# First weight unit in halves, odd mixer with q and k first, its probabilities scaled on GpSimd

### Which function is being tuned?

```python
for layer in range(2):
    x = x + 0.5 * swiglu(rms_norm(x, ffn1_norm[layer]), ...)
    h = rms_norm(x, mix_norm[layer])
    x = x + (even_mixer if layer % 2 == 0 else odd_mixer)(h, ...)
    x = x + 0.5 * swiglu(rms_norm(x, ffn2_norm[layer]), ...)
...
def odd_mixer(h, w_qkv, rel_bias, w_out, rows):
    q, k, v = jnp.split(h @ w_qkv, 3, axis=-1)
    ...
    # neighbourhood_attention: scores + relative bias inside a window of 4 rows x 16 columns
    s = jnp.einsum('bchd,bacwhd->bhcaw', q_r, k_win) * scale + bias
    p = jax.nn.softmax(s, axis=-1)
    o = jnp.einsum('bhcaw,bacwhd->bchd', p, v_win)
    return o @ w_out
```

### What does the change do?

The first weight unit is loaded and split in two halves, and the first norm's order on ScalarE and VectorE follows. X is loaded in column halves, behind the identity matrix. The even mixer's second unit is split ahead of the norm's last h_lo. The relative bias is loaded in 4 transfers instead of 64, half of them earlier. The odd mixer projects q and k first and V's halves later, uses four banks for the first pairs' sums, and GpSimd scales its probabilities. VectorE takes h_lo of a pair one step later, in the even mixer too.

```diff
+        def split_hi_start(act, part):
+            f = slice(part * UNIT // 2, (part + 1) * UNIT // 2)
+            if part == 0:
+                act.wait_ge(start_in, 16)
+            else:
+                act.wait_ge(w_landed[0], 16)
+            act.activation(w_hi[0][:, f], raw[0][:, f], ACT.Copy).then_inc((start_hi, w_hi_ready)[part], 1)
+        def split_lo_start(dve, part):
+            f = slice(part * UNIT // 2, (part + 1) * UNIT // 2)
+            dve.wait_ge((start_hi, w_hi_ready)[part], 1)
+            dve.tensor_tensor(w_lo[0][:, f], raw[0][:, f], w_hi[0][:, f].bitcast(F32),
+                              ALU.subtract).then_inc((start_lo, w_lo_ready)[part], 1)
...
@@ scalar
-            n_ffn1_0.act(act)
-            split_hi(act, 0)
+            for part in range(2):
+                n_ffn1_0.act_hi(act, 2 * part)
+                n_ffn1_0.act_hi(act, 2 * part + 1)
+                split_hi_start(act, part)
             split_hi(act, 1)
+            for q in range(4):
+                n_ffn1_0.act_square(act, q)
@@ vector
-            for q in range(4):
-                n_ffn1_0.dve_lo(dve, q)
+            for part in range(2):
+                n_ffn1_0.dve_lo(dve, 2 * part)
+                n_ffn1_0.dve_lo(dve, 2 * part + 1)
+                split_lo_start(dve, part)
+            split_lo(dve, 1)
             n_ffn1_0.dve_rs(dve)
-            split_lo(dve, 0)
-            split_lo(dve, 1)
...
@@ Proj.pe
+                if self.feat_first and n == 0:
+                    feat_unit_first(pe, self.u0, chunk.bank, self.norm)
+                elif isinstance(chunk, Proj.Feat):
+                    feat_unit(pe, self.u0 + n, chunk.bank, ready=ready,
+                              between=self.norm.pe_wide if self.feat_first and n == 1 else None)
...
@@ Attention
-            def dve_scale(self, dve, g):
-                dve.wait_ge(self.inverse, g + 1)
+            def scale(self, eng, g):
+                eng.wait_ge(self.inverse, g + 1)
                 for tb in range(TB):
                     p = p_sb[:, g % 2, tb * S:(tb + 1) * S]
-                    m = dve.tensor_scalar(p, p, rinv[:, g, tb:tb + 1], None, ALU.mult)
+                    m = eng.tensor_scalar(p, p, rinv[:, g, tb:tb + 1], None, ALU.mult)
                 m.then_inc(self.scaled, 1)
+            def pool(self, pool, s):
+                if 2 <= s <= self.n + 1:
+                    self.scale(pool, s - 2)
...
@@ Attention.dve
                     self.dve_inverse(dve, s - 2)
-                    if not self.causal:
-                        self.dve_scale(dve, s - 2)
+                    if not self.causal and not self.by_pool:
+                        self.scale(dve, s - 2)
...
-                pair = self.pair_of(s)
+                pair = self.pair_of(s - 1)
...
-        n_mix_0 = LateNorm(1, first_unit["even_in"] + 1, 16, wides=None, **after_ffn)
+        n_mix_0 = LateNorm(1, first_unit["even_in"] + 1, 16, wides=None, early_split=True, **after_ffn)
...
@@ att_odd
-                            lambda g: bias_flat[:, g], (2, 3), out_step=8,
-                            rows_reversed=True, inputs_free=first_unit["odd_in"] + 12)
+                            lambda g: bias_flat[:, g], (2, 3), out_steps=(9, 10, 11, 13, 15, 17, 19, 21),
+                            out_banks=(4, 5, 6, 7, 4, 5, 4, 5), by_pool=True, rows_reversed=True, inputs_free=first_unit["odd_in"] + 12)
...
-                      [odd_v(0, 0), odd_qk(0, 0, 6, 1), odd_qk(8, 0, 7, 1), odd_qk(0, 1, 6, 2), odd_qk(8, 1, 7, 3),
-                       odd_qk(0, 2, 6, 4), odd_qk(8, 2, 7, 5), odd_v(1, 7), odd_qk(0, 3, 6, 8), odd_qk(8, 3, 7, 8)])
+                      [odd_qk(0, 0, 6, 0), odd_qk(8, 0, 7, 0), odd_qk(0, 1, 6, 1), odd_qk(8, 1, 7, 2), odd_v(0, 4, 0),
+                       odd_qk(0, 2, 6, 3), odd_qk(8, 2, 7, 4), odd_qk(0, 3, 6, 6), odd_qk(8, 3, 7, 7), odd_v(1, 6, (8, 9))])
+        att_odd.values_after[4] = lambda pe: odd_in.wait_read(pe, 10)
...
-        ODD = [("unit", 0), ("unit", 1), ("wide", 0), ("unit", 2), ("unit", 3)]
-        for s in range(8):
-            ODD += [("att", s), ("unit", 4 + s)]
-        ODD += att(8, 16) + [("out", 0)] + att(16, 19) + [("out", 1)] + att(19, 23) + [("out", 2), ("out", 3)]
-
-        ODD_NEEDS = {0: 3, 4: 5, 8: 8, 12: 10}
+        ODD = [("unit", n) for n in range(3)]
+        for s in range(9):
+            ODD += [("att", s), ("unit", 3 + s)]
+        ODD += att(9, 15) + [("out", 0)] + att(15, 19) + [("out", 1)] + att(19, 23) + [("out", 2), ("out", 3)]
+
+        ODD_NEEDS = {0: 2, 4: 4, 5: 5, 8: 7, 12: 9}
```

More of the change, by code:

```diff
@@ L53 @@
 REL_H = 15
+REL_N = 5 * REL_W + GRID_W
 LEVELS = (32, 16, 8, 4, 2, 1)
@@ L213, in build @@
         XN_r = as_f32r("xn_r", "xn_tok", [P, KC, S])
+        rel_rows = rowvec[:, :, :].rearrange("p a n -> p (a n)")[:, 0:8 * REL_N]
         rowvec_r = as_f32r("rowvec_r", "rowvec", [P, 2, DM])
@@ L282, in split_lo, with load_start @@
                               ALU.subtract).then_inc(w_lo_ready, 1)
+        start_in = sem("start_in")
+        start_hi = sem("start_hi")
+        start_lo = sem("start_lo")
+        def split_hi_start(act, part):
[10 more added lines that the diff above has]
+                              ALU.subtract).then_inc((start_lo, w_lo_ready)[part], 1)
+        def load_start(sp, w):
+            for part in range(2):
+                rows = slice(part * DM // 2, (part + 1) * DM // 2)
+                sp.dma_start(feat_view(raw[0])[:, 4 * part:4 * part + 4, :],
+                             w[rows, 0:256].rearrange("(k p) n -> p k n", p=P)).then_inc((start_in, w_landed[0])[part], 16)
         def load_unit(sp, n, src, view, i=0):
@@ L338, in feat_unit_first @@
             slot = n % RING
-            pe.wait_ge(w_lo_ready, n + 1)
+            if n == 0:
+                pe.wait_ge(start_lo, 1)
+            else:
+                pe.wait_ge(w_lo_ready, n + 1)
             a, b = feat_view(w_hi[slot]), feat_view(w_lo[slot])
             for half in range(2):
+                if n == 0 and half == 1:
+                    pe.wait_ge(w_lo_ready, 1)
                 for t in range(2):
@@ L436, in build, with __init__ @@
             wide_ready = sem("late_wide_ready")
-            def __init__(self, at, second_unit, gain, banks, wides, lo_after):
-                self.at, self.second_unit, self.banks = at, second_unit, banks
+            def __init__(self, at, second_unit, gain, banks, wides, lo_after, early_split=False):
+                self.at, self.second_unit, self.banks, self.early_split = at, second_unit, banks, early_split
                 self.gain, self.wides, self.lo_after = gain, wides, lo_after
@@ L446, in x_wait @@
                 else:
-                    eng.wait_ge(x_in[QUARTERS[q][0]], 16)
+                    eng.wait_ge(x_in[QUARTERS[q][1]], 16)
             def gain_col(self, kk):
@@ L504, in dve_after @@
                 for n in self.lo_after.get(q, ()):
+                    if n == 3 and self.early_split:
+                        split_lo(dve, self.second_unit)
                     self.dve_lo(dve, n)
@@ L512, in dve @@
             def dve(self, dve):
-                split_lo(dve, self.second_unit)
+                if not self.early_split:
+                    split_lo(dve, self.second_unit)
                 self.dve_rs(dve)
@@ L612, in sp @@
                 u = self.u0
-                load_unit(sp, u, feat_src(self.wg, 0), feat_view)
+                if u:
+                    load_unit(sp, u, feat_src(self.wg, 0), feat_view)
                 load_unit(sp, u + 1, feat_src(self.wu, 0), feat_view)
@@ L871, in __init__ @@
                 self.chunks = chunks
+                self.feat_first = self.late and isinstance(chunks[0], Proj.Feat)
+                self.by_dve = self.late and all(chunk.lo is not None for chunk in chunks)
                 self.units = []
@@ L890, in wait_read, with wait_banks @@
                     eng.wait_ge(self.lo_out, self.feats(chunks))
+            def wait_banks(self, eng, chunks):
+                if self.by_dve:
+                    eng.wait_ge(self.dve_out, chunks)
+                else:
+                    self.wait_read(eng, chunks)
             def feats(self, chunks):
@@ L897, in pe @@
                 _, chunk, j = self.units[n]
-                if j == 0 and chunk.free:
-                    self.wait_read(pe, chunk.free)
+                first_free, second_free = chunk.free if isinstance(chunk.free, tuple) else (chunk.free, 0)
+                if j == 0 and first_free:
+                    self.wait_banks(pe, first_free)
                 ready = self.norm.ready if n < 2 and j == n else None
@@ L904, in turn, with second_bank @@
                     self.norm.pe_turn(pe, 3)
-                if isinstance(chunk, Proj.Feat):
-                    feat_unit(pe, self.u0 + n, chunk.bank, ready=ready)
+                def second_bank(pe):
+                    self.wait_banks(pe, second_free)
+                if self.feat_first and n == 0:
```

(90 more changed lines are left out.)

### What did one profiled run look like?

One profiled execution on the slowest core, in us unless ns is written; L12 is line 12 of the kernel. 1 busy time (PEld: TensorE's weight loads), 2 busy tenths in 40 slices (PEclk: granted clock), 3 DMA queues, 4 the chain that ended last, 5 costly groups with the idle time before them and its releaser, 6 DMA issues.

```text
span 1490.9 us, 22956 instructions
## 1 busy us (share of the span) xinstructions
PE 1386.3 (93%) x9133; PEld 1268.8 (85%) x9133; DVE 934.4 (63%) x1285; ACT 656.8 (44%) x846; POOL 203.4 (14%) x201
## 2 busy tenths in 40 slices
PE   5999999899799999999989999999979888899996
PEld 5999987678799999999888879999968876799995
DVE  4655566775556566555646656555687747776767
ACT  4444353654434454434535445343436433255452
POOL 0200004018797000000011000000021300000000
PEclk8999999999999999999989899999989979899998
DMA  6755543139756546555444135565632323455551
GB/s 202 232 195 183 183 141 113 57 63 199 205 184 196 177 155 204 191 177 195 137 146 142 57 127 182 185 195 174 194 109 92 115 69 106 149 188 189 185 186 40
DMA packets 165573, 231.83 MB, mean 155 GB/s; under 512 B 4867, under 2 KB 134082, under 8 KB 165392
## 3 DMA queue, kind: packets, MB, share of 16 engines
q1 hardware_dynamic: 161792, 221.33, 45.9%
q0 software_dynamic: 3728, 9.79, 3.7%
HBM read 230.05 MB, written 1.05 MB: 155 GB/s over the span
## 4 chain that ended last, share of the span: by engine, by line
PE 82%; DVE 9%; ACT 4%; issue 2%; DMA 2%; POOL 0%; ACTq 0%; DVEq 0%; SPq 0%; POOLq 0%
PE ps L313 26%; PE ps L314 25%; PE ps L315 25%; DVE w_lo L281 2%; DMA raw<-in_ffn_w_gate_dram 2%; PE ps L1035 1%; ACT w_hi L273 1%; PE ps L1862 1%; PE ps L463 1%; ACT h_hi L482 1%; ACT p_sb L1108 1%; PE ps L348 0%; PE ps L1661 0%; DVE x_tok L1365 0%; PE ps L349 0%
## 5 line engine op out<-in xcount | busy, mean ns | idle before, releaser
L281 DVE TENSOR_TENSOR w_lo<-raw,w_hi 128x2048 fp32r<-128x2048 f32 x209 | 484.7, 2322 | 183.5 <-ACT w_hi L273 183.4
L313 PE MATMUL ps<-h_hi,w_hi 128*128 128x256 f32 x1952 | 560.6, 287 | 14.9 <-DVE w_lo L281 7.5
L314 PE MATMUL ps<-h_hi,w_lo 128*128 128x256 f32 x1952 | 558.2, 286 | 0.0
L315 PE MATMUL ps<-h_lo,w_hi 128*128 128x256 f32 x1952 | 557.8, 286 | 0.0
L273 ACT ACTIVATE w_hi<-raw 128x2048 fp32r<-128x2048 f32 x209 | 398.5, 1911 | 294.9 <-PE ps L315 267.1
L313 PEld LDWEIGHTS ps<-h_hi,w_hi 128*128 128x128 f32 x1952 | 380.6, 195 | 20.0 <-DVE w_lo L281 7.9
L314 PEld LDWEIGHTS ps<-h_hi,w_lo 128*128 128x128 f32 x1952 | 380.9, 195 | 1.7
L315 PEld LDWEIGHTS ps<-h_lo,w_hi 128*128 128x128 f32 x1952 | 380.5, 195 | 0.0
L313 PE MATMUL ps<-w_hi,gu_hi 128*128 128x512 f32 x400 | 156.2, 391 | 0.0
L314 PE MATMUL ps<-w_hi,gu_lo 128*128 128x512 f32 x400 | 156.2, 391 | 0.0
L315 PE MATMUL ps<-w_lo,gu_hi 128*128 128x512 f32 x400 | 155.6, 389 | 0.0
(11 more groups left out here) (282 smaller groups left out, 1511.7 us busy)
## 6 DMA issues: line engine op xcount, KB each, us to landing
raw<-in_ffn_w_gate_dram SPq DMA_DIRECT2D x44, 1024.0 KB, 5.3
raw<-in_ffn_w_up_dram SPq DMA_DIRECT2D x44, 1024.0 KB, 5.4
raw<-in_ffn_w_down_dram SPq DMA_DIRECT2D x44, 1024.0 KB, 4.9
raw<-in_w_up_dram SPq DMA_DIRECT2D x22, 1024.0 KB, 5.1
raw<-in_w_in_dram SPq DMA_DIRECT2D x14, 1024.0 KB, 5.3
raw<-in_odd_w_qkv_dram SPq DMA_DIRECT2D x12, 1024.0 KB, 5.2
raw<-in_w_down_dram SPq DMA_DIRECT2D x11, 1024.0 KB, 4.9
raw<-in_even_w_in_dram SPq DMA_DIRECT2D x6, 1024.0 KB, 5.1
```

The source lines that it names most:

```text
L281: dve.tensor_tensor(w_lo[slot][:, :], raw[slot][:, :], w_hi[slot][:, :].bitcast(F32), ALU.subtract).then_inc(w_lo_ready, 1)
L313: mm(o, ahi, bhi, start=first, stop=False)
L314: mm(o, alo, bhi, start=False, stop=False)
L315: return mm(o, ahi, blo, start=False, stop=last)
```

### What were the times without the change?

| | |
|---|---|
| median of 3 runs | 1495.47 us (1494.93 to 1496.1) |
| the profiled execution | 1492.75 us, its span 1490.9 us |
| mean granted TensorE clock | 0.957 |
| TensorE (PE) matmul busy | 1386.3 us, 93% |
| VectorE (DVE) busy | 934.4 us, 63% |
| ScalarE (ACT) busy | 656.8 us, 44% |
| GpSimd (POOL) busy | 203.4 us, 14% |
| chain that ended last | PE 82%, DVE 9%, ACT 4% |

### Did it help?

Change in run time: -3.0%.

The changed kernel takes 1451.12 us (median of 4 runs, 1446.52 to 1454.96) against 1495.78 us of the kernel before (4 runs, 1494.93 to 1496.26): a ratio of 0.9701, 95% interval 0.9671 to 0.973. It is faster, by 44.7 us. The profiled execution took 1452.13 us, its span 1450.3 us, 40.6 us less than the span before; the rest of the 44.7 lies in the spread of the runs.

What follows compares the result with a forecast made beforehand. TensorE was taken to set the pace nearly everywhere, with the change acting where it doesn't. Gains of 5.5 + 1 + 9 + 6.5 = 22 us gave 1473.5 us, with 1464 to 1486 in 8 cases of 10.

Steps and rivals of the forecast that it cites:

- the sum itself: Whole kernel: gains of 5.5 at the start, 1 in the even mixer, 9 and 6.5 in the odd mixer, 22 us.
- The first weight product: Kernel start: first product at about 13.7 instead of 19.66 us, needing only eight scalings and half splits; gain 5.5 us.
- The even mixer was to gain 1 us: Even mixer's projection: second unit split before the last h_lo removes about 1.8 us wait; later subtraction returns some 0.8.
- projecting q and k first: Odd mixer's projection: removes 7 of 9.1 us of TensorE waits (w_lo, V evacuation, k-lo), plus about 2 us of clock.
- the prediction credited 6.5 us: Odd mixer, 835.0 to 844.3 us and the next 20.2: half of 3 us idle and 10 us clock.
- VectorE's relief: Odd mixer's heads: VectorE loses 0.7 us a head of scaling, GpSimd needs about 2.2 us a head instead; within the 6.5.
- The way to a slower kernel: Odd mixer: GpSimd's 1.5 us more a head exposed, 24 us, plus 10 us half clock; about 1514 us; chance slower 0.04.

### Why was the prediction wrong?

The forecast was 1473.5 us (1464 to 1486), a gain of 22 us; measured were 1451.1 us, a gain of 44.7. The direction was right, the size half. The main causes of the measured outcome are two: the odd mixer's new order with its four banks (19.2 us between the profiles), and the bias load, which stopped starving the second feed-forward of weights (14.6 us).

- **The step that failed: the sum itself, 5.5 + 1 + 9 + 6.5 = 22 us, had no term for the bias load.** Before, 64 transfers of 64 KB in rows of 256 bytes, 4.20 MB in all, ran beside the second feed-forward's weights; they held the DMA engines for 59.5% of 64 us, a weight unit took 27.14 us to land, and the stage took 203.9 us where the same work one layer later took 189.4. With 4 transfers, 1.79 MB, it takes 189.3 us. With the old load put back alone in the changed kernel, the stage took 204.8 us and the kernel 1468.45; with the new load alone in the kernel before, 189.3 us and 1479.55. GpSimd's own work in that stage (120 us busy before, 35 after) is no rival: VectorE was no busier beside it (116.2 against 118.0 us), and TensorE's two long waits followed late weights. Whether fewer transfers, longer rows or fewer bytes brought the relief wasn't run apart. The Trainium skill, "DMA: Bandwidth & Descriptors", section "Specifications", asks for transfers of at least 512 bytes for line rate. This case agrees in direction: 609 us of engine time for 4.20 MB is 145 us a MB for rows of 256 bytes, 133 us for 1.79 MB is 74 us a MB for rows of 876 bytes.
- **What the missing term leaves.** With 14.6 us for the bias load the sum would have been 36.6 us, against 40.6 between the profiles. The even mixer gave 3.5 us more than its term and the odd mixer 3.7 more; the first feed-forward gave 1.1 less, and the other stages lost 2.1.
- **The first weight product was to start at 13.7 us, for a gain of 5.5 us.** It came at 15.15 us, the stage gained 4.4. The term counted half a split on ScalarE (1.0 us) behind the scalings and left out eight h_lo, which take VectorE 2.16 us between the scalings and the half w_lo. Its listed parts also add up to 13.4 us, not 13.7.
- **The even mixer was to gain 1 us: a wait of 1.8 us less, 0.8 us given back by h_lo a step later.** It gained 4.5: that wait is gone, TensorE's waits for VectorE's gu_hi fell from 5.3 to 3.8 us, and its busy time fell by 1.2 us. The slowed stretch behind the wait of 1.8 us is gone (TensorE 8.18 us busy at 0.83 in the ten us with the wait before, 10.00 at 1.00 after). That h_lo a step later costs 0.8 us shows nowhere; the parts weren't run apart.
- **In the odd mixer, projecting q and k first was to give 9 us, 7 of waits and 2 of clock.** With that order alone, two banks and the old steps kept, it took 151.1 us against 162.0 with the old order (both with GpSimd scaling): 10.9 us, 7.5 of idle time and 3.4 of busy time. The step held.
- **Behind it the prediction credited 6.5 us, half of 3 us idle and half of 10 us clock, partly from VectorE's relief.** The four banks, the new steps, the later h_lo and the units' places gave 9.6 us (151.1 to 141.5), 0.8 of it idle time and 8.8 busy time: too much credit for the idle, too little for the clock. VectorE's relief gave none of it: with the scaling put back on VectorE the odd mixer took 139.2 us and the kernel 1450.45, and with GpSimd scaling in the old order the odd mixer took 162.0 us against 160.7.
- **The way to a slower kernel was GpSimd's latency, exposed for all 16 heads (24 us).** It cost 3.3 us of waits over four heads; two passes took 2 x 0.976 us, a little less than the 2.2 estimated.

What stays open: which of banks, steps and places keeps the clock up in the odd mixer. The part behind the odd mixer took 600.8 us before and 602.8 after, on unchanged code, at a clock of 0.95 and 0.94; the changed kernel with its whole bias load after the even mixer has the same code there and took 600.6 us. So these 2.0 us are no larger than the spread between profiles, and runs of the changed kernel spread over 8 us.

### What carries over to other kernels?

Where a program runs the same stage several times, compare their times in the trace before: a stage that takes 203.9 us here and 189.4 there has a price tag on it, whatever the summary says of the engines. The chain that ended last showed it too: it had 2% of its length, the 27.14 us, in the transfer of a feed-forward weight. Cost every changed transfer by the share of the DMA engines that it takes, and ask which loads run beside it, even if the engine that issues it has time. And split a change of several parts into its terms: GpSimd's scaling was worth nothing that could be measured, while the order and the banks around it carried the odd mixer.

### What did the runs show of the hardware?

GpSimd's elementwise work slows VectorE's smallest operations. With the changed kernel's whole bias load moved behind the even mixer, in a dependent chain of eleven operations on 128x2, ten took 0.60 to 0.64 us beside a row of GpSimd additions, against 0.15 to 0.17 us in the changed kernel, without them; the last, begun as the additions ended, took 0.16 us again. The chain took 6.6 instead of 2.1 us and cost TensorE 3.4 us of waiting. The Trainium skill, "SBUF — State Buffer", section "SBUF: two separate sides", has a VectorE operation with two SBUF inputs and a GpSimd operation that reads SBUF share a pair of ports, which the first to start holds to its end. The trace agrees for these operations: from 339.53 us on, eight additions start 0.64 us apart, and behind each, by 0.1 us, starts one VectorE operation that ends about when the addition does. It does not fit everywhere: in the changed kernel a w_lo, 2.28 us alone, started at 343.53 us inside a GpSimd multiplication that ran from 342.57 to 347.20 us, and ended at 348.11; held up until 347.20 it would have ended at about 349.5.

The clock's price can be as large as the waits, but it does not follow their sum. From the kernel before to the changed one, 9.7 us less idle time of TensorE in the odd mixer came with 9.5 us less busy time for the same matmuls. From the run with two banks and the old steps to the changed kernel, 0.8 us less idle time came with 8.8 us less busy time. In each case less of the stage ran at the lower of the two levels, 1.2 instead of 2.4 GHz: before, a granted clock of 0.50 in the 20.2 us behind 9.3 us in which TensorE was busy for 6.11; with two banks, 0.50 in the 20 us behind ten in which it was busy for 8.00; in the changed kernel, 0.80 in the ten us behind ten in which it was busy for 7.71.
